# Block-by-block projection weights, and where the first cached keys and values of the dense attention are loaded

**Profiler page.** One profiled execution on the slowest core, in us unless ns is written; L12 is line 12 of the kernel. 1 busy time (PEld: TensorE's weight loads), 2 busy tenths in 40 slices (PEclk: granted clock), 3 DMA queues, 4 the chain that ended last, 5 costly groups with the idle time before them and its releaser, 6 DMA issues. The chain is left out here.

```text
span 1912.5 us, 29698 instructions
## 1 busy us (share of the span) xinstructions
PE 1646.2 (86%) x10426; PEld 976.9 (51%) x10427; DVE 866.9 (45%) x2380; ACT 495.6 (26%) x1134; POOL 187.3 (10%) x260
## 2 busy tenths in 40 slices
PE   6999999999965879998988889799962998999990
PEld 3455555555544557775556656545531443444440
DVE  1455656555552334444776555433340323333334
ACT  1112221222202223334766555411100111111110
POOL 0011101111100001210000000000004100000003
PEclk9999999999977989996999999899975999999995
DMA  9210101100046764453644431232361678762227
GB/s 315 73 46 18 35 29 39 39 31 24 18 164 212 237 164 114 122 146 109 214 163 151 138 126 38 100 101 94 103 221 33 211 248 300 275 234 102 88 77 291
DMA packets 137697, 250.75 MB, mean 131 GB/s; under 512 B 23404, under 2 KB 105372, under 8 KB 137052
## 3 DMA queue, kind: packets, MB, share of 16 engines
q1 hardware_dynamic: 122828, 176.27, 28.8%
q0 software_dynamic: 10048, 56.12, 8.6%
q10 hardware_dynamic: 4704, 16.80, 2.2%
HBM read 204.27 MB, written 74.23 MB: 146 GB/s over the span
## 5 line engine op out<-in xcount | busy, mean ns | idle before, releaser
L390 PE MATMUL p_acc<-sa_room,p_hT 128*128 128x384 f32 (+2 forms) x1152 | 423.7, 522 | 11.6 <-DMA b_s<-in_state_b 4.8
L390 PEld LDWEIGHTS p_acc<-sa_room,p_hT 128*128 128x128 f32 x1152 | 216.4, 191 | 193.0 <-issue 104.6
L2419 PE MATMUL m_hid<-m_w,m_xT 128*128 x512 | 230.6, 604 | 15.4 <-DMA m_w<-in_moe_w 13.0
L2419 PEld LDWEIGHTS m_hid<-m_w,m_xT 128*128 128x128 f32 x512 | 98.6, 194 | 142.3 <-issue 142.3
L2791 DVE COPY m_xT<-m_tp 128x512 f32<-128x512 f32 x32 | 22.1, 692 | 275.3 <-PE m_tp L2411 275.3
L2363 PE MATMUL m_acc<-m_wo,m_catT 128*128 128x512 f32 (+1 forms) x288 | 134.1, 621 | 9.6 <-DVE m_st L2646 5.8
L1247 ACT ACTIVATE pa_p<-pa_p,pa_nb 128x64 f32<-128x64 f32 (+8 forms) x192 | 123.5, 644 | 37.4 <-DVE pa_nb L1282 36.1
L2436 PE MATMUL m_acc<-m_w,m_hT 128*128 x256 | 118.2, 605 | 2.4 <-ACT m_hT L2523 2.4
L1163 PE MATMUL pa_tp<-pa_ident,pa_p 128*128 128x128 f32 (+1 forms) x660 | 107.0, 293 | 10.3 <-ACT pa_pT L1236 6.6
L1236 ACT ACTIVATE pa_pT<-pa_tp 128x512 f32<-128x512 f32 (+2 forms) x144 | 74.6, 537 | 85.3 <-PE pa_tp L1163 84.8
L1163 PEld LDWEIGHTS pa_tp<-pa_ident,pa_p 128*128 128x128 f32 (+1 forms) x660 | 71.3, 143 | 49.1 <-issue 20.0
(11 more groups left out here) (374 smaller groups left out, 2217.3 us busy)
## 6 DMA issues: line engine op xcount, KB each, us to landing
m_w<-in_moe_w SPq DMA_DIRECT2D x48, 1024.0 KB, 10.0
sa_room<-in_cache_a SPq DMA_DIRECT2D x16, 1536.0 KB
out_a_s<-in_cache_a POOLq DMA_DIRECT2D x8, 3048.0 KB
sc_x<-in_cache_c SPq DMA_DIRECT2D x64, 256.0 KB, 4.1
tmp_ys<-m_cat ACTq DMA_DIRECT2D x16, 512.0 KB, 3.1
tmp_ys<-m_x ACTq DMA_DIRECT2D x16, 512.0 KB, 3.8
sa_room<-in_w_in SPq DMA_DIRECT2D x3, 2048.0 KB, 18.3
sa_room<-in_w_in SPq DMA_DIRECT2D x4, 1536.0 KB, 12.5
```

Of the source, the lines that this page charges most:

```text
L390: last = pe.matmul(bank(i, c)[:, 0:cw], hT[i % 2][:, k, :], w[:, k, c0:c0 + cw], start=k == 0, stop=k == KD - 1)
L2419: last = pe.matmul(hid[s][:, :], xT[:, k, :], w13[:, bass.ds(e % WB * KD + k, 1), :].rearrange("p o n -> p (o n)"), start=k == 0, stop=k = ...
```

**Starting point.**

| what | value |
|---|---|
| median of 3 runs | 1916.64 us (1914.8 to 1922.02) |
| profiled execution, its own time | 1914.22 us |
| its span | 1912.5 us |
| PE busy | 1646.2 us (86%) |
| DVE busy | 866.9 us (45%) |
| ACT busy | 495.6 us (26%) |
| loads `sa_room<-in_cache_a` | 16 of 1536.0 KB |
| loads `sa_room<-in_w_in` | 8; median to landing 18.3 us (3 of 2048.0 KB), 12.5 us (4 of 1536.0 KB) |

**Reference program.**

```python
pt = jnp.split(rms_norm(x, attn_norm) @ w_in, SPLIT_IDX, axis=-1)      # 1024 -> 3346 columns
a_q, a_k, a_v = rms_norm(hd(pt[0], H_A), a_qn), rms_norm(hd(pt[1], H_A), a_kn), hd(pt[2], H_A)
...
a_all = jnp.concatenate([a_buf, jnp.stack([a_k, a_v], axis=2)], axis=1)  # a_buf: the cache, 1024 rows
o_a = dilated_attention_sample(a_q, a_all[:, :, 0], a_all[:, :, 1], n_a)
```

**Change tried.** The weights of each block of columns become one contiguous part of the tensor, with its eight k slices inside. The cached keys and values get tiles of their own that lie on these parts: the first pair's keys on BQ and BV, its values on AQ and AK, the second pair's on AV, CQ and on CKC, CKW. SP issues the first pair's keys in the last tile, when PE has done BV and ahead of the store of AQ, and its values when PE has done AK, ahead of the store of CQ. The second pair's loads stay where all eight were.

```diff
--- before.py
+++ after.py
@@ -142,18 +142,31 @@
 
 
     NC = PAST // P
-    SIZE = NC * 768
+    SIZE = NC * 384
 
     def __init__(self, nc):
         super().__init__(nc, "sa_", "left")
         self.room = self.sb("room", [P, KD * D_IN])
         place = lambda at, n, rows=P: self.room[0:rows, at:at + n]
-        self.kv = [[place((2 * b + s) * self.SIZE, self.SIZE).rearrange("p (c n) -> p c n", n=768) for s in range(2)]
-                   for b in range(2)]
-        rest = 4 * self.SIZE
+        self.w, at = {}, 0
+        for c, (_, cw) in COLUMNS.items():
+            self.w[c] = place(at, KD * cw).rearrange("p (k n) -> p k n", n=cw)
+            at += KD * cw
+        assert at == KD * D_IN
+        self.start, at = {}, 0
+        for c, (_, cw) in COLUMNS.items():
+            self.start[c] = at
+            at += KD * cw
+        seqs = lambda c: [place(self.start[c] + s * self.SIZE, self.SIZE).rearrange("p (c n) -> p c n", n=384)
+                          for s in range(2)]
+        self.kv = [[seqs("BQ"), seqs("AV")], [seqs("AQ"), seqs("CKC")]]
+        rest = 2 * self.SIZE
         self.ident, self.q = place(rest, P), place(rest + P, 384, N_DEC)
         self.new0 = [place(rest + 512 + 768 * s, 768, DEC_S) for s in range(2)]
-        assert rest + 512 + 2 * 768 <= KD * D_IN
+        assert rest + 512 + 2 * 768 <= self.start["AQ"]
+        assert self.start["AQ"] + 2 * self.SIZE <= self.start["AV"]
+        assert self.start["AV"] + 2 * self.SIZE <= self.start["CKC"]
+        assert self.start["CKC"] + 2 * self.SIZE <= KD * D_IN
         self.b_state, self.b_ob = self.sb("b_state", [P, HB, HD]), self.sb("b_ob", [P, 256])
         self.b_stored, self.s_stored = Count(self.sem("b_stored"), 16), self.sem("s_stored")
         self.const_in = self.sem("const_in")
@@ -162,7 +175,7 @@
     def load_kv(self, sp, t, i, half):
         b, c = i % 2, slice(384 * half, 384 * half + 384)
         for s in range(2):
-            sp.dma_start(self.kv[b][s][:, :, c], t["cache_a"][2 * i + s, :, c].rearrange("(c p) n -> p c n", p=P)
+            sp.dma_start(self.kv[half][b][s][:, :, :], t["cache_a"][2 * i + s, :, c].rearrange("(c p) n -> p c n", p=P)
                          ).then_inc((self.k_in, self.v_in)[half][b].sem, 16)
 
     def load_new(self, sp, t, i, half, new):
@@ -172,15 +185,15 @@
             sp.dma_start(new[s][:, c], t["a_kv"][SEQ + n * DEC_S:SEQ + (n + 1) * DEC_S, c]
                          ).then_inc((self.k_in, self.v_in)[half][i % 2].sem, 16)
 
-    def load_first(self, sp, t):
+    def load_keys(self, sp, t):
         sp.dma_start(self.ident, t["ident"][:, :]).then_inc(self.const_in, 16)
         sp.dma_start(self.q, t["zr"][SEQ:N_TOK, Z_AQ:Z_AQ + 384]).then_inc(self.const_in, 16)
         self.load_kv(sp, t, 0, 0)
         self.load_new(sp, t, 0, 0, self.new0)
+
+    def load_values(self, sp, t):
         self.load_kv(sp, t, 0, 1)
         self.load_new(sp, t, 0, 1, self.new0)
-        self.load_kv(sp, t, 1, 0)
-        self.load_kv(sp, t, 1, 1)
 
 
 def project(nc, t):
@@ -197,7 +210,7 @@
         psb = lambda name, shape: ctx.enter_context(nc.psum_tensor("b_" + name, shape, F32))
         sem = ctx.enter_context(semaphores(nc, "p_"))
         ident = sb("ident", [P, P])
-        w = dense.room[:, :].rearrange("p (k n) -> p k n", n=D_IN)
+        w = dense.w
         gx = sb("gx", [P, KD])
         gains = sb("gains", [P, 5, HD])
         x = sb("x", [P, D])
@@ -298,7 +311,7 @@
                 sp.dma_start(gx[:, :], t["attn_norm"][0, :].rearrange("(k p) -> p k", p=P),
                              allow_slow_non_contiguous=True).then_inc(const_in, 16)
                 for c, (c0, cw) in enumerate(COLUMNS.values()):
-                    sp.dma_start(w[:, :, c0:c0 + cw],
+                    sp.dma_start(w[CH[c]][:, :, :],
                                  t["w_in"][0, :, c0:c0 + cw].rearrange("(k p) n -> p k n", p=P)
                                  ).then_inc(w_in[c], 16)
                     if c == 1:
@@ -318,6 +331,14 @@
                 def stores(i):
                     rows = token_rows(i)
                     for c in CH:
+                        if i == TILES - 1 and c == "AQ":
+                            for a in ("AQ", "AK", "AV"):
+                                waits(sp, seen, (z_out[a].sem, z_out[a].at(1)))
+                            waits(sp, seen, (pe_z.sem, pe_z.at(i, CH.index("BV") + 1)))
+                            dense.load_keys(sp, t)
+                        if i == TILES - 1 and c == "CQ":
+                            waits(sp, seen, (pe_z.sem, pe_z.at(i, CH.index("AK") + 1)))
+                            dense.load_values(sp, t)
                         if c[0] == "B":
                             continue
                         if c in COPIED:
@@ -352,10 +373,9 @@
                 sp.dma_start(x[:, :], t["x"][token_rows(1), :]).then_inc(x_in.sem, 16)
                 for i in range(TILES):
                     stores(i)
-                for c in ("AQ", "AK", "AV"):
-                    waits(sp, seen, (z_out[c].sem, z_out[c].at(1)))
                 waits(sp, seen, (pe_z.sem, pe_z.at(TILES - 1, len(CH))))
-                dense.load_first(sp, t)
+                dense.load_kv(sp, t, 1, 0)
+                dense.load_kv(sp, t, 1, 1)
                 store_b(TILES - 1)
                 for h in range(HB):
                     sp.dma_start(t["s_p"][h, :, :], state[hrow(h), h, :]).then_inc(dense.s_stored, 16)
@@ -387,7 +407,7 @@
                     if i == 0:
                         pe.wait_ge(w_in[CH.index(c)], 16)
                     for k in range(KD):
-                        last = pe.matmul(bank(i, c)[:, 0:cw], hT[i % 2][:, k, :], w[:, k, c0:c0 + cw],
+                        last = pe.matmul(bank(i, c)[:, 0:cw], hT[i % 2][:, k, :], w[c][:, k, :],
                                          start=k == 0, stop=k == KD - 1)
                     pe_z.did(last, c)
 
@@ -1348,7 +1368,7 @@
         dense = t["dense"]
         ctx.enter_context(dense.tensors)
         sem = ctx.enter_context(semaphores(nc, "sa_", [dense]))
-        ident, q, kv = dense.ident, dense.q, dense.kv
+        ident, q, (past_k, past_v) = dense.ident, dense.q, dense.kv
         mask = sb("mask", [P, NK])
         qz = sb("qz", [P, DEC_B, 3, HD])
         new = [dense.new0, [sb(f"new1{s}", [DEC_S, 768]) for s in range(2)]]
@@ -1473,7 +1493,7 @@
                         if n < 6:
                             for c in range(4):
                                 last = pe.transpose(dst[:, c * P:(c + 1) * P],
-                                                    kv[i % 2][s][:, 4 * (n % 2) + c, (n // 2) * P:(n // 2 + 1) * P],
+                                                    past_k[i % 2][s][:, 4 * (n % 2) + c, (n // 2) * P:(n // 2 + 1) * P],
                                                     ident[:, :])
                         else:
                             for pr in range(3):
@@ -1515,10 +1535,10 @@
                             kn = P if c < NC else DEC_S
                             for j in range(4):
                                 s, h = j // 2, 2 * r + j % 2
-                                vs = slice(384 + h * HD, 384 + h * HD + HD)
+                                vs, vn = slice(h * HD, h * HD + HD), slice(384 + h * HD, 384 + h * HD + HD)
                                 last = pe.matmul(op[b][32 * j:32 * j + 32, r * HD:(r + 1) * HD],
                                                  pT[0:kn, c, HD * s + h * DEC_S:HD * s + h * DEC_S + 32],
-                                                 kv[b][s][:, c, vs] if c < NC else new[b][s][:, vs],
+                                                 past_v[b][s][:, c, vs] if c < NC else new[b][s][:, vn],
                                                  start=c == 0, stop=c == NC)
                     pe_s.did(last, "values")
 
```

**Estimate beforehand.** The prediction took SP's list of DMA issues ahead of the dense attention's barrier as the bound. An earlier barrier gave 19.5 us and the mask perhaps 1, rounded to 20: 1916.6 - 20 = 1897 us, between 1891 and 1904.

**After the run.** New time over old: 0.9902, so faster.

| | before | after |
|---|---|---|
| median of 4 runs | 1915.72 us (1912.64 to 1922.02) | 1897.99 us (1895.94 to 1899.02) |
| ratio to before | | 0.9902, 95% interval 0.9875 to 0.9929 |
| span of the profiled execution | 1912.5 us | 1897.3 us |
| PE's wait for the barrier ahead of the dense attention | 27.5 us | 9.6 us |
| DVE's last result in `project` to PE's first matmul behind the barrier | 22.7 us | 4.8 us |

The lines in the new program are some 20 higher (L1451 is L1471). First the waits, PE's and SP's, of the kernel after the change (line, releaser: total, times, longest). PE's row answers to the earlier trace rows.

A forecast was written before the change was run, and what follows sets the result against it.

The forecast's parts named there:

- That SP's issues end the stage: End of the projection: SP's list of DMA issues, not PE or DVE, sets when the stage ends; SP issues until 587.2.
- That SP would then wait for DVE's last result: End of the projection: SP's issues run well ahead of the loads, so SP waits for DVE's last result at 566.4.
- The small stores at 2 to 3 us in a queue nearly empty: Ahead of the barrier: five small stores take 2 to 3 us in a queue nearly empty, from 6.9 in the full one.
- The barrier open at 569.5 instead of 589: Ahead of the dense attention: the barrier opens at about 569.5 us instead of 589, a gain of 19.5 us.
- The mask about 1 us better: Behind the barrier: the mask shifts along, perhaps 1 us better as less stands in front of it.
- The layout counted as nothing: Weights in the projection: same bytes, same row lengths and same 512 columns for PE, so no time counted.
- Later stages keep the shift: Stages after the dense attention: they follow behind barriers and so keep the whole shift.
- The strongest way to the other side: Projection: block layout or cache traffic slows it by more than 20 us, about 1922 us; slower by over 0.5%: chance 0.02.

**Why the prediction was right.**

The change makes the kernel 17.7 us faster (1915.72 to 1897.99; 20 us less, 1897, was forecast) because SP comes to the barrier ahead of the dense attention earlier: before, eight cache loads of 1.5 MB stood in its list of DMA issues, and the queue was so full that the last four took 14.0 us to issue and the small stores behind them 6.9 us, while DVE's last result had been ready since 566.4. With four of the loads issued in the last tile, PE's wait for the barrier is 9.6 instead of 27.5 us.

- **That SP's issues end the stage, not arithmetic and not the landing of the data: right, and shown.** With the second pair's four loads merely moved behind the barrier, in the old layout and with nothing loaded earlier, PE waited 9.8 us and the kernel took 1900.91 us against 1915.69. That is 14.8 of some 18 us. With the keys early but the values late, six loads stood there, PE waited 17.2 us and the kernel took 1907.32 us.
- **That SP would then wait for DVE's last result: right.** SP stands 6.0 us for it and issues the first small store 0.1 us behind it.
- **The small stores at 2 to 3 us in a queue nearly empty, from 6.9: the time right, the reason only in part.** They took 2.8 us, but the queue was not empty: the DMA moved 373 GB/s from 569 to 573, all the while that they were issued. Fewer loads ahead of them was enough: with six loads instead of four behind the last block they took 6.9 us again.
- **The barrier open at 569.5 instead of 589, 19.5 us: too much.** The sum took the end of SP's last issue for the time after (569.5) and PE's first matmul for the time before (589); between these two lie 1.84 us before and 1.85 after, which it left out. The wait fell by 17.9 us. In the profiled execution PE started only 15.4 us earlier (589.0 to 573.6), because the last tile ran 2.4 us late there; this is no price of the change: the lateness was there before the first early load, and over ten traces the last tile's BV block (the second of its eight blocks of columns, ahead of all early loads) starts anywhere from 500.9 to 503.8, old layout (501.1 to 503.3) and new (500.9 to 503.8) alike.
- **The mask about 1 us better: right.** DVE, which waits for it ahead of its first copies of transposed keys, has it 4.3 us behind PE's start, before 5.3.
- **Not foreseen: the clock at the start of the dense attention.** Before, the first scores began 13.6 us behind PE's start, PE being granted 1.2 GHz until about 601; after, 10.2 us, with 2.4 GHz granted before 577. Together with the mask that gave 3.5 us back in this trace, so the first scores were 18.9 us earlier (602.7 to 583.8). A second trace of the same program had 11.9 us and 2.4 GHz only past 581, so the size of this term moves from run to run. "TensorE: Matmul & The Clock Gate" of the Trainium skill, section "Part 1: The HAM clock gate (the 'warmup' mystery)", says that activity releases the clock and that the moment differs between runs; these two traces agree with both. The missing barrier time and this gain nearly cancel: the sum was right partly by luck. The time of 1897 us was met a little more closely than the gain: of 20 us 17.7 came, and the median before, 1916.64 us when the forecast was made, is 1915.72 with one run more. The stretch of the kernel before in which its clock rose (us, then busy time and count of PE, PEld, DVE, ACT, POOL, then PEclk, DMA share, GB/s), and its first scores:

```profile
600.00:602.00 2.00, 2.00 (x16) 1.83 (x15) 1.16 (x2) 0.66 (x3) 0.00 (x0) 0.78 0.00 0
...
602.66 5.67 PE L1492 MATMUL sa_sc<-sa_kT,sa_qz 128*64 128x512 f32 x36 [0.46 <-ACT sa_kT L1550]
```

- **The layout counted as nothing: right.** Alone it took 1916.94 us against 1915.69, ratio 1.0003 (0.9992 to 1.0013).
- **Later stages keep the shift: right within the spread of a trace.** The sparse attention starts 17.4 us earlier, the prompt's scores 17.9, the experts' first products 18.3; the end 15.2 in the profiled pair, 17.7 by the medians. Counted from DVE's last result, which leaves out the lateness of the last tile, the sparse attention starts 103.9 us after the change and 123.8 us before it.

The strongest way to the other side, early traffic that slows the last tile, did not come: PE was busy 51.1 of the 52 us beside the early loads, in which the DMA moved 149 GB/s on the mean, and from its BV block to DVE's last result the last tile took 65.3 us, before as after.

What the change bought by a new layout can be had by order alone. With the old layout, no early load, the second pair's loads and the last stores behind the barrier, and the mask waited for at the first softmax, the kernel took 1896.48 us. That does not make the early loads worthless: the changed kernel with those stores behind the barrier and the later wait for the mask took 1893.32 us, ratio 0.9881 (0.9854 to 0.9908), the lowest median of all, and in the traces the sparse attention starts 100.6 us behind DVE's last result with the early loads and 103.9 without. These 3 us are within the spread of the runs, and so is the step from the changed kernel.

**What to carry to other kernels.**

Look at what an engine has to issue ahead of a barrier, not only at what it waits for: transfers that the next stage needs late belong behind the barrier, and small stores ahead of big loads where their data is ready. A barrier that opens sooner pays only up to the next wait, so follow the first instructions behind it, the mask and PE's clock here, before you count the gain.

**What the runs showed of the hardware that was not expected.**

- The price of issuing a transfer lies in the queue in front of it. A 1.5 MB load took 0.6 us to issue into an idle queue (1.20 us for two). Of the four that stood behind four others in the kernel before (14.04 us in all) the first took 1.36 us and the next three 4.11, 4.34 and 4.10. A 128 KB store took 3.65 us behind those, and 0.36 behind fewer. "DMA: Bandwidth & Descriptors" of the Trainium skill, section "Issuing engines are not separate DMA queues", calls the issue time usually small relative to the transfer itself. Here, behind a full queue, it is as long as the transfer itself, which by an estimate from the rate shown (1.5 MB at 373 GB/s) takes 4.2 us, and the measurement decides.
- A stop of PE soon after it starts went with a late clock. With PE stopped for 3.4 us by copies that waited for the mask, 2.4 GHz was granted only past 581, and the first scores began 15.0 us behind PE's start; in the three traces in which DVE took the mask later and PE did not stop they began 10.0 us behind it, each time. In the other seven, with stops for those copies of 0.7 to 3.4 us, it was 10.2 to 15.0 us. How much of this the stop does is open: the changed kernel had 10.2 us in one trace, with a stop of 1.2 us, and 11.9 in another, with one of 0.7.
